# Attention scores as six fp32r products in two halves of the array and two banks

### What does this kernel compute?

```python
s = jnp.einsum('bnqkgd,bnskd->bnkgqs', qb.astype(f32), kb.astype(f32)) * (ATT_HEAD_DIM ** -0.5)
s = s - slopes[None, None, :, :, None, None] * dist[None, :, None, None]
s = jnp.where(mask[None, :, None, None], s, -jnp.inf)
mx = jnp.maximum(jnp.max(s, axis=-1), sink)
p = jnp.exp(s - mx[..., None])
den = jnp.sum(p, axis=-1) + jnp.exp(sink - mx)
o = jnp.einsum('bnkgqs,bnskd->bnqkgd', p / den[..., None], vb.astype(f32))
```

### Which lines change?

For the 8 prompt units the queries and keys are split into hi and lo (fp32r). The scores of key head 0 use partitions 0 to 63 and go to work[0], those of key head 1 use partitions 64 to 127 and go to the upper half of the gates' bank; three products for each head, taken in turn. GpSimd splits the queries of unit n+1 in step "att" n, ScalarE and VectorE split the keys once. Both heads' scores stand at the head of the step, also in the decode units, which stay fp32. As the bank is now shared, the gates wait until the scores in it are read, and the scores until the gates are read. Rows f_lo and i_lo give way to f_row and i_row.

```diff
+    score_bank = [work[0][:, 0:KEYS], gate_bank[:, KEYS:2 * KEYS]]
# gpsimd
+            elif step == "kT" and n == 0 or step == "att" and n + 1 < 2 * GRP:
+                u = 0 if step == "kT" else n + 1
+                j, queries, _, _, _ = unit(u)
+                if u == 0:
+                    pool.wait_ge(qs_sb, 4)
+                if u >= 2:
+                    pool.wait_ge(S_ps, u - 1)
+                pool.tensor_copy(q_hi[u % 2][:], qa[:, j, queries]).then_inc(q_split, 1)
+                pool.wait_ge(q_split, 2 * u + 1)
+                pool.tensor_tensor(q_lo[u % 2][:], qa[:, j, queries], q_hi[u % 2][:], ALU.subtract).then_inc(q_split, 1)
# scalar, step "gates": f_lo, i_lo -> f_row, i_row
+                if n >= 1:
+                    act.wait_ge(cols_done, n)
# scalar, step "kT" 0
-                act.activation(kT[:], work[0][:, 0:3 * P], ACT.Copy)
+                act.activation(kT_hi[:], work[0][:, 0:3 * P], ACT.Copy).then_inc(kT_split, 1)
# tensor
-        def scores(u, g):
+        def scores(u):
             j, queries, r, keys, tile = unit(u)
-            k_from = kT_dec[:] if tile == 2 else kT[:, tile * P:tile * P + KEYS]
-            d, S = slice(g * HD, (g + 1) * HD), work[0][:].rearrange("p (g k) -> p g k", g=KVH)
-            return pe.matmul(S[0:r, g, 0:sum(keys)], qa[d, j, queries], k_from[d, :], start=True, stop=True)
+            halves = [(slice(g * HD, (g + 1) * HD), score_bank[g]) for g in range(KVH)]
+            if tile == 2:
+                for d, out in halves:
+                    ins = pe.matmul(out[0:r, 0:sum(keys)], qa[d, j, queries], kT_dec[d, :], start=True, stop=True)
+                return ins
+            k, hi, lo = slice(tile * P, tile * P + KEYS), q_hi[u % 2], q_lo[u % 2]
+            for n, (q, keys_of) in enumerate(((hi, kT_hi), (lo, kT_hi), (hi, kT_lo))):
+                for d, out in halves:
+                    ins = pe.matmul(out[:], q[d, :], keys_of[d, k], start=n == 0, stop=n == 2)
+            return ins
# tensor, step "gates"
+                if in_gate_bank["scores"]:
+                    pe.wait_ge(soft_v, (in_gate_bank["scores"] - 1) * SOFT_V + 2)
+                in_gate_bank["set"] = s
# tensor, step "att"
                 if n < UNITS:
                     pe.wait_ge(kT_sb, 1)
+                    pe.wait_ge(kT_split, 2)
+                    if n < 2 * GRP:
+                        pe.wait_ge(q_split, 2 * n + 2)
                     if n >= 1:
                         pe.wait_ge(soft_v, (n - 1) * SOFT_V + 2)
-                    scores(n, 0).then_inc(S_first, 1)
+                    pe.wait_ge(row_v, in_gate_bank["set"] * ROW_V + 2)
+                    in_gate_bank["scores"] = n + 1
+                    scores(n).then_inc(S_ps, 1)
...
-                if n < UNITS:
-                    pe.wait_ge(S_first, n + 1)
-                    scores(n, 1).then_inc(S_ps, 1)
# vector, step "att": S[:, g, :] -> score_bank[g]; step "kT" 0
+                dve.wait_ge(kT_split, 1)
+                dve.tensor_tensor(kT_lo[:], work[0][:, 0:3 * P], kT_hi[:], ALU.subtract).then_inc(kT_split, 1)
```

More of the change, by code:

```diff
@@ L304, in program @@
     w_gate, wg_raw = area("w_gate", [P, KC, P], F32R), area("wg_raw", [P, KC, P // 2])
-    f_lo, i_lo = area("f_lo", [HEADS, BLK]), area("i_lo", [HEADS, BLK])
+    kT_lo = area("kT_lo", [P, 3 * P], F32R)
     area = Place(nc, GATE_AREA, X_AREA)
@@ L334, in program @@
     kva = [area(f"kva{n}", [P, 2 * P]) for n in range(4)]
-    kT = area("kT", [P, 3 * P])
+    kT_hi = area("kT_hi", [P, 3 * P], F32R)
     x_raw_main = Place(nc, area.next, SCRATCH_AREA)("x_raw_main", [P, KC, MT])
@@ L339, in program @@
     probsT = area("probsT", [P, 2, 2, P])
-    kT_dec, cache_v = area("kT_dec", [P, KEYS_DEC]), area("cache_v", [WINDOW, P])
+    q_hi, q_lo = ([area(f"{name}{n}", [P, P], F32R) for n in (0, 1)] for name in ("q_hi", "q_lo"))
+    kT_dec = area("kT_dec", [P, KEYS_DEC])
     negdist, negdist_dec = area("negdist", [P, 2, KEYS]), area("negdist_dec", [DECQ, KEYS_DEC])
@@ L381, in program @@
     tops = area("tops", [P, 7, 2])
+    cache_v = area("cache_v", [WINDOW, P])
     TOP, NEG, SINK, SUM, SINK_EXP, DEN, SHARE = range(7)
@@ L413, in program @@
     kva_ps, kva_sb, qs_ps, qs_sb, kT_ps, kT_sb, o_step = sems("kva_ps kva_sb qs_ps qs_sb kT_ps kT_sb o_step")
-    S_first, S_ps, soft_v, soft_a, PT_ps, PT_sb, oT_done, oT_hi, oT_lo = sems("scores_first scores_ps soft_v soft_a probsT_ps probsT_sb oT_ps oT_hi oT_lo")
+    S_ps, soft_v, soft_a, PT_ps, PT_sb, oT_done, oT_hi, oT_lo = sems("scores_ps soft_v soft_a probsT_ps probsT_sb oT_ps oT_hi oT_lo")
+    q_split, kT_split = sems("q_split kT_split")
     bc_ps, bc_v, bc_a, n_made = sems("bc_ps bc_v bc_a n_made")
@@ L699, in _ @@
                 w = DEC if n == SET_DEC else BLK
+                if n >= 1:
+                    act.wait_ge(cols_done, n)
                 act.wait_ge(gates_ps, n + 1)
-                act.activation(f_lo[:, 0:w], gate_bank[LO_ROWS + F_ROWS:LO_ROWS + F_ROWS + HEADS, 0:w], ACT.Copy)
-                act.activation(i_lo[:, 0:w], gate_bank[LO_ROWS:LO_ROWS + HEADS, 0:w], ACT.Copy).then_inc(gates_lo, 1)
+                act.activation(f_row[:, 0:w], gate_bank[LO_ROWS + F_ROWS:LO_ROWS + F_ROWS + HEADS, 0:w], ACT.Copy)
+                act.activation(i_row[:, 0:w], gate_bank[LO_ROWS:LO_ROWS + HEADS, 0:w], ACT.Copy).then_inc(gates_lo, 1)
             elif step == "w":
@@ L869, in project @@
             return ins
-        def scores(u, g):
+        def scores(u):
             j, queries, r, keys, tile = unit(u)
-            k_from = kT_dec[:] if tile == 2 else kT[:, tile * P:tile * P + KEYS]
-            d, S = slice(g * HD, (g + 1) * HD), work[0][:].rearrange("p (g k) -> p g k", g=KVH)
-            return pe.matmul(S[0:r, g, 0:sum(keys)], qa[d, j, queries], k_from[d, :], start=True, stop=True)
+            halves = [(slice(g * HD, (g + 1) * HD), score_bank[g]) for g in range(KVH)]
[8 more added lines that the diff above has]
+            return ins
+        in_gate_bank = {"scores": 0}
         in_small_bank = {}
@@ L1196, in _ @@
                 dve.wait_ge(gates_lo, s + 1)
-                dve.tensor_tensor(f, gate_bank[F_ROWS:F_ROWS + HEADS, 0:w], f_lo[:, 0:w], ALU.add).then_inc(row_v, 1)
-                dve.tensor_tensor(i, gate_bank[0:HEADS, 0:w], i_lo[:, 0:w], ALU.add).then_inc(row_v, 1)
+                dve.tensor_tensor(f, gate_bank[F_ROWS:F_ROWS + HEADS, 0:w], f, ALU.add).then_inc(row_v, 1)
+                dve.tensor_tensor(i, gate_bank[0:HEADS, 0:w], i, ALU.add).then_inc(row_v, 1)
                 dve.wait_ge(row_v, v + 1)
@@ L1314, in _ @@
                     at = soft[u % 2][0:r, :, 0:sum(keys)]
-                    S = work[0][:].rearrange("p (g k) -> p g k", g=KVH)[0:r, :, 0:sum(keys)]
                     far = negdist_dec[:] if tile == 2 else negdist[:, tile, :]
@@ L1325, in _ @@
                         slope = 2.0 ** (-(GRP * g + j + 1) * 8.0 / AH)
-                        dve.scalar_tensor_tensor(at[:, g, :], far, slope, S[:, g, :], ALU.mult, ALU.add).then_inc(soft_v, 1)
+                        dve.scalar_tensor_tensor(at[:, g, :], far, slope, score_bank[g][0:r, 0:sum(keys)], ALU.mult, ALU.add).then_inc(soft_v, 1)
                     dve.wait_ge(soft_v, v + 2)
@@ L1340, in _ @@
                     dve.tensor_tensor(at, at, share.unsqueeze(2).to_broadcast([r, KVH, sum(keys)]), ALU.mult).then_inc(soft_v, 1)
+            elif step == "kT" and n == 0:
+                dve.wait_ge(kT_split, 1)
+                dve.tensor_tensor(kT_lo[:], work[0][:, 0:3 * P], kT_hi[:], ALU.subtract).then_inc(kT_split, 1)
             elif step == "bc_split":
```

### What did one profiled run look like?

How to read it: one execution, slowest core, us unless ns; L and a number is a source line. 1 busy time by engine, 2 the same in 40 slices (tenths; PEclk the granted TensorE clock), 3 DMA queues, 4 the chain that set the end, 5 groups by cost and what they waited for, 6 DMA issues and landing times.

```text
span 604.7 us, 9948 instructions; the slowest of 8 cores (601.0 to 604.7 us)
## 1 busy us (share of the span) xinstructions
PE 581.0 (96%) x3907; PEld 519.4 (86%) x3907; DVE 361.8 (60%) x724; ACT 277.4 (46%) x535; POOL 114.2 (19%) x103
## 2 busy tenths in 40 slices
PE   1899999999999999999999999999999999999994
PEld 1898787877777777889879889999999999999994
DVE  3876657474857567535244348599888455355364
ACT  4865434242442335313156457465554354354563
POOL 0504212112040404000001414322222010010013
PEclk9899999999999999999999999999999999999998
DMA  8753502020202020200405605375555555555501
GB/s 216 249 210 93 204 0 71 2 70 1 72 1 72 1 70 1 73 0 27 140 2 177 208 1 209 97 267 196 175 179 191 188 175 182 193 184 175 175 2 71
DMA packets 26206, 69.77 MB, mean 115 GB/s; under 512 B 2752, under 2 KB 11624, under 8 KB 25264
## 3 DMA queue, kind: packets, MB, share of 16 engines
q1 hardware_dynamic: 26160, 69.14, 34.4%
HBM read 67.37 MB, written 1.86 MB: 114 GB/s over the span
## 4 chain that ended last, share of the span: by engine, by line
PE 93%; ACT 2%; DMA 2%; DVE 1%; POOL 1%; issue 0%; DVEq 0%; SPq 0%; ACTq 0%; POOLq 0%
PE bank L100 26%; PE bank L102 25%; PE bank L101 25%; PE state_sums L966 3%; PE bank L876 2%; DMA group_raw<-w_group 2%; PE bank L904 1%; PE bank L905 1%; PE bank L1021 1%; PE bank L1032 1%; POOL x_sq L636 1%; PE bank L893 1%; PE bank L941 1%; ACT group_hi L709 1%; PE bank L1085 1%; PE bank L1087 0%
## 5 line engine op out<-in xcount | busy, mean ns | idle before, releaser
L100 PE MATMUL bank<-kv_hi,x_hi 128*128 128x512 f32 x272 | 110.9, 408 | 0.0
L1396 DVE TENSOR_TENSOR slab_lo<-slab_raw,slab_hi 128x1024 fp32r<-128x1024 f32 x76 | 104.7, 1396 | 9.2 <-ACT slab_hi L822 8.9
L102 PE MATMUL bank<-kv_hi,x_lo 128*128 128x512 f32 x272 | 107.3, 395 | 0.0
L101 PE MATMUL bank<-kv_lo,x_hi 128*128 128x512 f32 x272 | 107.0, 393 | 0.0
L822 ACT ACTIVATE slab_hi<-slab_raw 128x1024 fp32r<-128x1024 f32 x82 | 85.1, 1053 | 24.7 <-DMA slab_raw<-slabs 24.4
L100 PE MATMUL bank<-h_hi,slab_hi 128*128 128x260 f32 x320 | 90.5, 283 | 0.0
L102 PE MATMUL bank<-h_hi,slab_lo 128*128 128x260 f32 x320 | 90.3, 282 | 0.0
L101 PE MATMUL bank<-h_lo,slab_hi 128*128 128x260 f32 x320 | 90.2, 282 | 0.0
L636 POOL TENSOR_TENSOR x_sq<-x_sq 128x512 f32<-128x512 f32 (+3 forms) x32 | 50.5, 1578 | 184.5 <-ACT x_sq L678 165.1
L102 PE MATMUL bank<-u_hi,slab_lo 128*128 128x260 f32 x256 | 72.3, 283 | 0.0
L100 PE MATMUL bank<-u_hi,slab_hi 128*128 128x260 f32 x256 | 72.3, 282 | 0.0
(11 more groups left out here) (316 smaller groups left out, 1080.6 us busy)
## 6 DMA issues: line engine op xcount, KB each, us to landing
slab_raw<-slabs SPq DMA_DIRECT2D x82, 512.0 KB, 3.8
x_raw<-x_pre SPq DMA_DIRECT2D x14, 512.0 KB, 5.1
group_raw<-w_group SPq DMA_DIRECT2D x6, 1024.0 KB, 8.1
kv_raw<-w_kv SPq DMA_DIRECT2D x8, 512.0 KB, 9.4
x_raw_main<-x_main SPq DMA_DIRECT2D x2, 520.0 KB, 8.4
x_raw<-x_main SPq DMA_DIRECT2D x2, 520.0 KB, 4.5
x_now<-x_main SPq DMA_DIRECT2D x1, 1040.0 KB, 9.3
y<-x_now SPq DMA_DIRECT2D x4, 260.0 KB, 2.5
```

What stands on the lines that cost most here:

```text
L100: pe.matmul(out, w_hi, x_hi, start=first, stop=False)
L101: pe.matmul(out, w_hi, x_lo, start=False, stop=False)
L102: return pe.matmul(out, w_lo, x_hi, start=False, stop=last)
L1396: dve.tensor_tensor(slab_lo[n % RING][:], slab_raw[n % RING][:], slab_hi[n % RING][:], ALU.subtract).then_inc(slab_lo_made, 1)
```

### What were the times without the change?

| what | value |
|---|---|
| time, median of 3 (lowest to highest) | 607.88 us (607.26 to 608.98) |
| the profiled execution: its own time / span in the profile | 606.48 us / 604.7 us |
| busy TensorE (PE) / VectorE / ScalarE / GpSimd | 581.0 / 361.8 / 277.4 / 114.2 us |
| chain that ended last, share of TensorE | 93% |
| PE busy from 75 to 115 us, 115 to 190 us, 190 to 270 us | 40.00, 75.00, 80.00 us, all of each stretch |
| PE L876 scores, prompt units: records, busy, mean | 32, 11.1 us, 428 ns |
| PE L876 scores, decode units: records, busy, mean | 16, 3.5 us, 296 ns |
| GpSimd sums of squares L636: count, busy, mean | 32, 50.5 us, 1578 ns |
| GpSimd idle before L636, ended by ScalarE's squares | 165.1 us |

### What was predicted before the run?

TensorE, never idle between 75 and 270 us, was taken to set the end. Gains of 6.0 and 0.4 us less 1.8 us lost made 4.6 us; with a little taken off, 603.6 us was predicted, between 601.4 and 606.2 us.

### Faster or slower?

The edit saved 0.79% of the run time.

The kernel takes 603.46 us (median of 5 executions, 602.54 us the lowest) against 608.83 us of the kernel before on the same chip. Executions in which one die ran at a lower granted clock than the other stand outside the comparison; without them the ratio is 0.9921, with a 95% interval of 0.9892 to 0.9949. The change makes the kernel faster by 0.8%.

A forecast was written before the change was run, and what follows sets the result against it.

The forecast's parts named there:

- TensorE sets the end: Between 75 and 270 us TensorE is never idle, so what a unit of attention takes there passes on to the end.
- 0.85 us gained by a prompt unit, at seven units: Prompt scores: 1.26 us of fp32 products become about 0.5 us, a product-kind change saves about 0.1 us; seven units gain 6.0 us.
- some overlap: Six fp32r products of a prompt unit: 0.72 us in a row, 0.36 us side by side; about 0.5 us expected.
- 0.1 us gained by a decode unit: The four decode units keep their products and only stop splitting them: 0.1 us each, 0.4 us in all.
- 1.8 us lost at the first unit, where the gates wait for the shared bank: Gates after the first unit wait until VectorE has read the scores at 76.88 us, instead of starting at 75.12 us.
- GpSimd's splits come in time: GpSimd's queue has room for two short operations a unit; the slower case, waits at four units, would lose 12.6 us.

### Why was the prediction right, and where it was not?

The prediction gave 603.6 us, and the kernel takes 603.46 us. It forecast 4.3 us less than the 607.88 us it started from, and the ratio of 0.9921 is 4.8 us of the 608.83 us compared. The way is the one that it described, but that the number came so close is luck: on the slowest core the decode units gained 1.2 us more than forecast and the first unit lost 1.4 us less, and a start 3.4 us later, which no term held, took that back.

**Main cause.** The scores of the two key heads now run at the same time, in two halves of the array, and are issued together. The kernel before had the two heads in these halves already, but in one bank: the program held the second head's product until the first had ended, and from the second unit on it put other work between them. Each fp32 product of 256 columns then held TensorE for 0.63 us, at two places of the step; now the six products of both heads take 0.55 us up to the next work. At the first unit, where nothing stood between the two products, the second began 0.75 us after the first, which had started at 73.74 us (kernel before, core 0):

```profile
74.49 0.70 PE L876 MATMUL bank<-kT,qa 64*128 64x256 f32 x2
```

The next work followed 1.38 us after the first product. With two plain fp32 products in two banks, issued together, it followed 0.63 us after it at the same place (core 1 of that run):

```profile
71.35 0.70 PE L889 MATMUL bank<-kT_hi,qa 64*128 64x256 f32 x4
71.98 0.39 PE L922 MATMUL bank<-x_hi,w_gate 128*128 128x256 f32 x1
```

From the first scores to the end of the attention's stretch the kernel before took 219.35 us on every core. With the change, and with its one new wait taken out, it took 210.5 to 210.8 us: 8.7 us less. When both heads were put into one half of the array, everything else equal, it took 213.34 us. So 2.5 to 2.8 us come from running side by side and 6.0 us from fp32r and from issuing the heads together, with 1.6 us of the decode units, which that run left alone, among them. But the two ways overlap: two plain fp32 products side by side, without any split, took 211.2 to 211.4 us, which is 8.0 us of the 8.7 us. Running the two heads side by side, which the second bank and the common issue brought, does nearly all of it; the data type in the title of the change adds 0.4 to 0.9 us. The second bank and the common issue were not tried apart.

**TensorE sets the end.** Right. Stretches of TensorE that got shorter reached the end: the part behind the attention stayed at 303.5 us on most cores, and when the new wait was removed the kernel took 600.73 us.

**0.85 us gained by a prompt unit, at seven units.** Right: 0.90 us at unit 2 (the step went from 3.09 to 2.19 us) and 0.9 us at each of the six others, 6.3 us in all where 6.0 us were forecast. The assumption of some overlap, six products in about 0.5 us, held.

**0.1 us gained by a decode unit.** This term was too small. Their products stayed fp32 and were only put side by side, but that also halves them: the pair takes 0.37 us, as the timeline of the kernel after shows, where each took 0.36 us before.

```profile
199.70 0.44 PE L895 MATMUL bank<-kT_dec,qa 64*4 64x160 f32 x4
200.07 0.66 PE L1055 MATMUL bank<-probsT,kva 128*64 128x128 f32 x8
```

The step of a decode unit became 0.36 us shorter at three of the four (from 2.25 to 1.89 us at one, from 2.47 to 2.11 us at two) and 0.55 us at the first (from 2.57 to 2.02 us), 1.6 us in all, and not 0.4 us.

**1.8 us lost at the first unit, where the gates wait for the shared bank.** The wait came, at that place only, and for the reason given: VectorE reads the scores late. Its size was only half seen. TensorE idled 2.2 to 2.6 us on four cores; as the scores themselves had become shorter, the gates there began 1.4 to 1.9 us later after the first score than before, about the 1.8 us forecast. On the other four, the slowest among them, TensorE came late itself, idled 1.2 us, and lost only 0.4 us (1.78 us from the first score to the gates, 1.38 us before). And on three of the four cores with the long wait the granted clock fell: on one, 0.61 as a mean over 4.40 us, 1.7 us more. That is the step that failed, since it took one length for all cores and priced the wait by its length alone. With unit 0's second head in another bank the wait and the low clock were both gone, and the kernel took 600.73 us.

The Trainium skill ("TensorE: Matmul & The Clock Gate", Part 1) says that the clock of the array is passed in full or halved by how busy TensorE has been. The products 0.43 us apart behind the idle time, 0.23 us before it, agree; on another core the clock stayed full behind 2.64 us of idle time.

**GpSimd's splits come in time.** Right: 0.29 and 0.47 us each, and no score waited for them. VectorE, not GpSimd, was the engine to watch.

**What was not in the prediction.** The start of the kernel, where the change does next to nothing, moved too: the first scores stood at 70.4 to 73.7 us before and at 72.2 to 77.1 us after. Four cores waited there 1.2 to 1.5 us for the first block's sums of squares, and ran at half the clock behind it; before, two cores waited there 0.9 and 1.0 us and kept the full clock. GpSimd makes the first of the added splits behind those sums, so the splits did not make the wait. In the five runs of other kernels the first scores stood at 70.7 to 76.6 us. Of the kernel before there is one profile; in its nine other executions on record the spans of the cores lay 4.4 to 6.1 us apart, against 3.7 us in the profiled one, so cores fell behind without the change too, though at which place is not known. Whether the change has a part in the late start, or the arrival of x from memory differs from run to run, stays open. On the slowest core it took back 3.4 us of the 7.6 us that the stretch gave.

### What carries over to other kernels?

Where two products use half of the contraction rows each, put them in the two halves of the array and in two banks, and issue them together without a wait between them, before changing their data type: here that alone halved the time of two fp32 products of 256 and of 160 columns, without any split. When a bank gets a second user, look up every place where the two uses follow each other directly, and what the reading engine does just then; here one such place took back 1.0 to 4.0 of 8.7 us, and an empty bank for that one unit removed it. Price a wait of TensorE not only by its length but look at the granted clock behind it.

### What did the runs show of the hardware that was not expected?

- The order in which products of the two halves are issued did not matter: with three for one half ahead of three for the other, the fourth started 0.01 us after the first, and the six took the same time (distances of 0.22 and 0.12 us in either order).
- fp32 products run side by side like fp32r: two of 256 columns in 0.63 us, two of 160 columns in 0.37 us, the time of one.
- After idle times of nearly one length the clock fell on some cores and not on others: behind 2.43 us on core 0 it was at 0.61 over 4.40 us, behind 2.6 us on core 2 it stayed at 1.00, and 1.46 us at another place (core 4), with short products behind them, were followed by a clock of 0.57 as a mean from 60 to 68 us.
